# A two-layer trunk with a routed expert stage: first stage, router chain, order of the overflow products, gathers and scatters are rearranged

### What is the reference?

```python
x = x + sliding_window_attention(rms_norm(x, attn_norm), attn_w_qkv, attn_sinks, attn_w_o)
x = x + swiglu(rms_norm(x, ffn_norm), ffn_w_gate, ffn_w_up, ffn_w_down)      # 1024 -> 2816 -> 1024
x = x + pooling_mixer(rms_norm(x, pool_norm), pool_w, pool_scale)            # windows 2, 4, 8, 16
t = rms_norm(x, moe_norm)                                                    # 256 tokens x 1024
logits = t @ w_router                                                        # 8 experts
top_val, top_idx = lax.top_k(logits, 2)
combine = sum(one_hot(top_idx, 8) * softmax(top_val)[..., None], axis=1)
for e in range(8):                                                           # 1024 -> 3584 -> 1024
    x = x + combine[:, e:e + 1] * swiglu(t, w_gate[e], w_up[e], w_down[e])
return rms_norm(x, final_norm)
```

### Which lines change?

- First stage: the norm gains are laid out on the host and come in one transfer into `gains`, without rows and a transpose; the first weight chunk comes in two halves and the queue waits for it before it issues the next; TensorE does 26 transposes of the identity at the start, and the values of tile 0 begin on the first half.
- Router chain: the residual itself is transposed instead of the normed tile, ScalarE copies it out, and the norm's gain is multiplied into the router's weights ahead (`router_ready`); the gap between the two best logits is scaled by `rstd`. The additions of the mixer's result come in halves, and 14 transposes of the identity are put between the products (`keep_busy`).
- Experts: the overflow products of a gate chunk and its up chunk run together behind both, those of two down chunks likewise. `xg` and `disp` have two sides; experts 2 and 3, 4 and 5, 6 and 7 are gathered together with 160 or 192 columns instead of 96 and 96, and the last, unused gather is gone. Expert 0 has no scatter. The transposes of the combination weights move from before the first down chunk to behind it.

```diff
         def _(sp):
             xt = x[0].rearrange("(t p) d -> t p d", p=P)
             sp.dma_start(xres[:, 0, :], xt[0]).then_inc(x_in[0], 16)
-            for i, g in enumerate((attn_norm, ffn_norm, pool_norm, moe_norm)):
-                sp.dma_start(gain_rows[KD * i:KD * i + KD, :],
-                             g[0].rearrange("(k p) -> k p", p=P)).then_inc(rows_in, 16)
+            sp.dma_start(gains[:, :], norm_gains).then_inc(gains_in, 16)
             sp.dma_start(xres[:, 1, :], xt[1]).then_inc(x_in[1], 16)
+            kv, kv_src = stream[C_QKV]
+            sp.dma_start(kv[:, 0:KD // 2, :], kv_src[:, 0:KD // 2, :]).then_inc(kv_half, 16)
+            sp.dma_start(kv[:, KD // 2:KD, :], kv_src[:, KD // 2:KD, :]).then_inc(full[0], 16)
+            sp.wait_ge(full[0], 16)
...
-            pool.wait_ge(pooled, 2 * T)
-            own.step(nc.gpsimd.memset(y[:, :, :], 0.0))
-            own.step(nc.gpsimd.memset(comb[:, :, NIT:NIT + 1], 0.0))
-            own.wait()
-            nc.gpsimd.memset(sc[:, :, :], 0.0).then_inc(zeros_ready, 1)
-
-            pool.wait_ge(zeros_ready, 1)
-            for done, n in ((y_ready, 2), (yx_ready, 2), (sc_ready, 1), (ctr_done, 1), (xadd_done, 4)):
+            pool.wait_ge(down0_done, 5)
+            own.step(nc.gpsimd.memset(ones, 1.0))
+            own.link(nc.gpsimd.memset(upper, 1.0))
+            nc.gpsimd.affine_select(out=upper, in_=upper, compare_op=ALU.is_gt, fill=0.0, base=0,
+                                    pattern=[[1, P]], channel_multiplier=-1).then_inc(tri_ready, 1)
+            nc.gpsimd.memset(comb[:, :, NIT:NIT + 1], 0.0).then_inc(zeros_ready, 1)
...
+            for done, n in ((y_ready, 2), (yx_ready, 2), (sc_ready, 1), (ctr_done, 1), (scat_done, 4), (xadd_done, 8)):
...
             preload(ACT.Sqrt)
-            for q in (2, 3):
-                for t in range(T):
-                    norm(q, t)
+            for t in range(T):
+                norm(2, t)
+            for t in range(T):
+                norm(3, t)
+                for kh in range(2):
+                    act.wait_ge(tr_done, 4 * T + 2 * t + kh + 1)
+                    nc.scalar.activation(rT[:, 4 * kh:4 * kh + 4, t * P:t * P + P],
+                                         bank[2 * t + kh][:, :].rearrange("p (k s) -> p k s", k=4),
+                                         ACT.Copy).then_inc(rT_ready, 1)
             preload(ACT.Exp)
...
-            add_x(0, 4, mix_done, 1)
+
+            def add_mix(t, h):
+                dve.wait_ge(mix_done if h else mixh_done, t + 1)
+                xs = xres[:, t, h * BANK:h * BANK + BANK]
+                if h:
+                    dve.wait_ge(xh_ready, t + 1)
+                nc.vector.tensor_tensor(xs, bank[4 + 2 * t + h][:, :], xs,
+                                        ALU.add).then_inc(x_ready if h else xh_ready, 1)
+
+            add_mix(0, 0)
+            add_mix(0, 1)
+            add_mix(1, 0)
             norm(3, 0)
-            add_x(1, 4, mix_done, 2)
-            keep_hT(0, 3 * KD, 0, 4 * T, rT)
+            add_mix(1, 1)
             norm(3, 1)
-            keep_hT(1, 3 * KD, 0, 4 * T, rT)
 
...
+            def keep_pair(e, half):
+                for b in range(2):
+                    k = 4 * half + 2 * b
+                    dve.wait_ge(gather_done, 2 * e + 2 * half + b + 1)
+                    gained(xg[:, k:k + 2, :], bank[6 + b][:, 0:4 * CAP].rearrange("p (k s) -> p k s", k=2),
+                           3 * KD + k, 2).then_inc(xg_ready, 1)
...
-            dispatch(0)
-
+            dispatch(0, 0)
...
+            nc.vector.tensor_copy(flags[:, :], flagf[:, :]).then_inc(flags_ready, 1)
+            keep_xg(0, 0)
             dve.wait_ge(egate_ready, 1)
             own.link(nc.vector.tensor_scalar(gate2[:, :, 2], gate2[:, :, 1], 1.0, None, ALU.add))
             own.link(nc.vector.reciprocal(gate2[:, :, 2], gate2[:, :, 2]))
...
+                    if j < 2 and (looped or it > 0):
                         scattered(it, j)
-                    if j == 1:
+                    if j == 1 and looped:
                         dve.wait_ge(gather_done, 2 * it + 2)
-                        dispatch(column(it + 1))
-                keep_xg(it + 2)
+                        dispatch(column(it + 1), 0)
+                    elif j == 1 and it == 0:
+                        dve.wait_ge(gather_done, 2)
+                        dispatch(column(1), 1)
+                    elif j == 1 and it % 2 and it < NE - 1:
+                        dve.wait_ge(gather_done, 2 * it + 2)
+                        dispatch(column(it + 1), 0)
+                        dispatch(column(it + 2), 1)
+                pair = not looped and it % 2 == 1 and it < NE - 1
+                if looped:
+                    keep_xg(it + 1, 0)
+                elif it == 0:
+                    keep_xg(1, 1)
                 for b in (1, 3):
+                    if pair:
+                        keep_pair(it + 1, b // 2)
...
             pe.wait_ge(ident_ready, 1)
-            pe.wait_ge(rows_in, 64)
-            nc.tensor.transpose(bank[7][:, 0:4 * KD], gain_rows[:, :],
-                                ident[0:4 * KD, 0:4 * KD]).then_inc(gains_T, 1)
+            for _ in range(26):
+                nc.tensor.transpose(bank[7][:, 0:P], ident[:, :], ident[:, :])
             transposes(0, 0)
+            w = stream[C_QKV][0]
+
+            def values_of(t, ks):
+                for k in ks:
+                    last = mm(bank[7][:, t * KVW:t * KVW + KVW], hT[:, k, t * P:t * P + P],
+                              w[:, k, KVW:2 * KVW], start=k == 0, stop=k == KD - 1)
+                return last
+
+            pe.wait_ge(kv_half, 16)
+            pe.wait_ge(hT_ready, 2)
+            values_of(0, range(KD // 2))
+            chunk_landed(C_QKV)
+            values_of(0, range(KD // 2, KD))
             pe.wait_ge(hT_ready, 2 * T)
-            pe.wait_ge(gains_ready, 1)
-            chunk_landed(C_QKV)
-            w = stream[C_QKV][0]
             for m in range(2):
                 for k in range(KD):
                     last = mm(bank[0][:, m * S:m * S + S], w[:, k, m * P:m * P + P], hT[:, k, :],
                               start=k == 0, stop=k == KD - 1)
             last.then_inc(qkv_done, 1)
-            for t in range(T):
-                for k in range(KD):
-                    last = mm(bank[1][:, t * KVW:t * KVW + KVW], hT[:, k, t * P:t * P + P],
-                              w[:, k, KVW:2 * KVW], start=k == 0, stop=k == KD - 1)
-            last.then_inc(qkv_done, 1)
+            values_of(1, range(KD)).then_inc(qkv_done, 1)
...
+            def keep_busy(n):
+
+                for _ in range(n):
+                    nc.tensor.transpose(bank[7][:, 0:P], ident[:, :], ident[:, :])
+
             pe.wait_ge(nrm_ready, 2 * T + 1)
...
             pool_mix(0, 0)
             pool_mix(1, 0)
+            pe.wait_ge(nrm_ready, 2 * T + 2)
+            pool_mix(1, 1)
             pe.wait_ge(pw_scaled, 1)
...
+            map_groups(0, 0)
+            map_groups(0, 1)
+            map_groups(1, 0)
+            pe.wait_ge(poolT_ready, 2 * T)
+            raw_transposes(0)
+            map_groups(1, 1)
+            pe.wait_ge(router_ready, 1)
+            pe.wait_ge(const_ready, 1)
+            logits(0)
+            raw_transposes(1)
+            keep_busy(4)
+            logits(1)
+            pe.wait_ge(tri_ready, 1)
             pe.wait_ge(mask_ready, 1)
             mm(bank[0][:, 0:NE], upper[:, :], mask[:, 0, :], start=True, stop=True)
             mm(bank[0][:, NE:2 * NE], ones[:, :], mask[:, 0, :], start=True, stop=False)
+            keep_busy(6)
...
             mm(bank[0][:, NE:2 * NE], upper[:, :], mask[:, 1, :], start=False, stop=True).then_inc(rank_done, 1)
...
             mm(bank[1][:, 0:NE], ones[:, :], mask[:, 1, :], start=False, stop=True).then_inc(rank_done, 1)
-
-            def gather(n):
-
-                pe.wait_ge(disp_ready, n)
-                pe.wait_ge(disp_part, n)
+            keep_busy(4)
+
+            def gather(e, side):
...
+            def gather_pair(e, half, second):
+
+                def tokens(n):
+                    for k in range(4 * half, 4 * half + 4):
+                        at = (k % 2) * 2 * CAP
...
+                            last = mm(bank[6 + k % 4 // 2][:, at:at + n], nrm[:, t, k * P:k * P + P],
+                                      disp[:, t, 0:n], start=t == 0, stop=t == 1)
+                        if k % 2:
+                            last.then_inc(gather_done, 1)
+
+                pe.wait_ge(disp_ready, e + 2)
+                pe.wait_ge(disp_part, e + 2)
+                if half:
+                    pe.wait_ge(xg_ready, 2 * e + 2)
+                with pe.If(second > 0):
+                    tokens(2 * CAP)
+                with pe.Else():
+                    tokens(CAP + BASE)
 
...
-                    with pe.If(ext > 0):
-
-                        if j >= 1:
```

(156 more changed lines are left out.)

164 lines of the change are left out of this document (77 added, 87 removed).

### What did one profiled run look like?

The page is one execution under the profiler, slowest core; times in us unless marked ns, Lnnn a source line. Parts: engine busy times, 40 slices in busy tenths (PEclk is TensorE's granted clock), DMA queues, the critical chain, the costliest instruction groups (busy, mean ns, idle before and its releaser), DMA issues.

```text
span 1207.8 us, 15302 instructions
## 1 busy us (share of the span) xinstructions
PE 1176.4 (97%) x6611; PEld 564.5 (47%) x6612; DVE 196.5 (16%) x393; ACT 127.2 (11%) x276; POOL 16.7 (1%) x54
## 2 busy tenths in 40 slices
PE   7999999999999999999999999999999999999996
PEld 5655988874465333334334233433423433343342
DVE  2642000000042210110112011011102101110112
ACT  1342000000021110000011000010100001110002
POOL 1300000000000000000000000000000000000000
PEclk9999999999998999999999999999999999999998
DMA  8425044536563997999999999999999999999991
GB/s 322 168 105 206 3 174 187 237 142 288 212 258 139 366 380 303 397 431 428 433 428 430 427 426 427 434 426 427 433 430 419 432 426 433 429 430 426 429 402 49
DMA packets 18614, 402.93 MB, mean 334 GB/s; under 512 B 3136, under 2 KB 3168, under 8 KB 3936
## 3 DMA queue, kind: packets, MB, share of 16 engines
q1 hardware_dynamic: 18528, 401.67, 79.2%
HBM read 400.61 MB, written 1.05 MB: 333 GB/s over the span
## 4 chain that ended last, share of the span: by engine, by line
PE 96%; DVE 2%; ACT 1%; DMA 1%; issue 0%; SPq 0%; DVEq 0%; ACTq 0%
PE bank L1209 32%; PE bank L1281 16%; PE bank L1075 12%; PE bank L1221 8%; PE bank L1109 6%; PE bank L1294 5%; PE bank L1179 3%; PE bank L980 2%; PE bank L1035 2%; PE bank L1188 1%; PE bank L1252 1%; PE bank L1193 1%; PE bank L964 1%; DMA ring<-attn_w_qkv 1%; PE bank L969 1%; PE bank L994 1%
## 5 line engine op out<-in xcount | busy, mean ns | idle before, releaser
L1209 PE MATMUL bank<-ring,arena 128*64 128x448 f32 x2048 | 394.4, 541 | 0.0
L1209 PEld LDWEIGHTS bank<-ring,arena 128*64 128x64 f32 x2048 | 143.5, 137 | 249.2 <-issue 249.1
L1281 PE MATMUL bank<-ring,arena 128*64 128x512 f32 x896 | 196.7, 594 | 0.0
L1075 PE MATMUL bank<-ring 128*128 128x256 f32 (+1 forms) x768 | 152.8, 362 | 0.0
L1075 PEld LDWEIGHTS bank<-ring 128*128 128x128 f32 x768 | 136.0, 190 | 17.0 <-issue 0.5
L1281 PEld LDWEIGHTS bank<-ring,arena 128*64 128x64 f32 x896 | 62.6, 137 | 127.9 <-issue 127.9
L1221 PE MATMUL bank<-ring,arena 128*32 128x448 f32 x1024 | 102.8, 542 | 0.0
L1109 PE MATMUL bank<-ring,arena 128*128 128x512 f32 x176 | 75.7, 592 | 0.0
L1221 PEld LDWEIGHTS bank<-ring,arena 128*32 128x32 f32 x1024 | 30.0, 109 | 69.8 <-issue 69.8
L857 DVE TENSOR_TENSOR arena<-bank,arena 128x448 f32<-128x448 f32 x32 | 20.0, 625 | 254.2 <-PE bank L1209 254.2
L1294 PE MATMUL bank<-ring,arena 128*32 128x512 f32 x448 | 58.0, 596 | 0.0
(11 more groups left out here) (154 smaller groups left out, 512.3 us busy)
## 6 DMA issues: line engine op xcount, KB each, us to landing
ring<-moe_w_gate SPq DMA_DIRECT2D x32, 3584.0 KB, 19.1
ring<-moe_w_up SPq DMA_DIRECT2D x32, 3584.0 KB, 21.2
ring<-moe_w_down SPq DMA_DIRECT2D x32, 3584.0 KB, 25.3
ring<-attn_w_qkv SPq DMA_DIRECT2D x3, 2048.0 KB, 13.6
ring<-ffn_w_gate SPq DMA_DIRECT2D x2, 3072.0 KB, 10.7
ring<-ffn_w_up SPq DMA_DIRECT2D x2, 3072.0 KB, 10.6
ring<-ffn_w_down SPq DMA_DIRECT2D x2, 3072.0 KB, 14.1
ring<-ffn_w_gate SPq DMA_DIRECT2D x2, 2560.0 KB, 13.5
```

Source lines behind the costliest of these rows:

```text
L1075: last = mm(bank[u % 4][:, half * S + ts.start:half * S + ts.stop], w[:, k, f:f + P], hT[:, k, ts], start=k == 0, stop=k == KD - 1)
L1209: last = mm(bank[2 * (j % 2) + up][64 * h:64 * h + 64, 0:FJ], xg[:, k, 0:BASE], w[:, k, h, :], start=k == 0, stop=k == KD - 1)
L1281: last = mm(bank[2][64 * h:64 * h + 64, :], hg[:, i0 + i, half * BASE:half * BASE + BASE], w[:, i, h * BANK:h * BANK + BANK], start=d == 0 ...
```

### What were the times without the change?

| | before |
|---|---|
| median of 3 runs | 1209.94 us (1209.86 to 1210.7) |
| the profiled execution's own time, and its span | 1209.54 us, 1207.8 us |
| TensorE (PE) busy | 1176.4 us, 97% |
| VectorE (DVE), ScalarE (ACT) busy | 196.5 us, 127.2 us |
| down products (L1281), 32 chunks | 196.7 us |
| gate and up products (L1209), 64 chunks | 394.4 us |
| HBM read | 400.61 MB |
| DMA rate, each of the stretches of 100 us from 550 to 1150 us | 427 to 430 GB/s, DMA engines busy 1.00 |
| DMA rate from 370 to 390 us and from 450 to 470 us | 126 and 242 GB/s |

### What was predicted before the run?

The prediction took TensorE as the limit, 10 to 12 us behind nearly full transfers. Start 4.5 and router 11 us (15.5 us) plus 11.5 us in the experts made 27 us: 1183 us, range 1174 to 1194 us.

### Faster or slower?

The kernel now needs 1.1% less time.

The changed kernel takes 1196.66 us (median of 6, 1192.07 to 1199.79) against 1209.9 us before (1208.93 to 1210.76): a ratio of 0.9888 (0.9863 to 0.9914). That is 13.2 us less. The forecast was 1183 us with a range of 1174 to 1194, so about half of the expected 27 us came.

The account below looks back on a forecast made before the run.

Parts of the forecast that it names:

- a shorter way to the experts: Before the expert stage: 4.5 us at the start and 11 us in the router, 15.5 us moving transfers and TensorE alike.
- Two limits close together, TensorE in front: Expert stage: TensorE never idle, DMA engines full from about 500 us at 427 to 430 GB/s, TensorE finishing later.
- Some 20 us of TensorE work saved in the experts: Experts: one gather gone 4.1 us, three pairs 10.8 us, scatter of zeros 3 us, fewer column-width switches a few more.
- The pairs of gathers: Experts: three gathers of two experts together, each saving about 3.6 us of TensorE time, 10.8 us in all.
- a few: Experts: fewer switches between 64- and 32-column products save TensorE a few us more.
- TensorE is 10 to 12 us behind the transfers: End of expert stage: last weights land near 1176.6 us, TensorE works until about 1196; transfers allow 10 to 12 us saved.
- The extra 1 us: Expert stage: TensorE frees expert 0's slots sooner, so transfers allow about 1 us more.
- 4.5 us from the first stage: Start: loading the first chunk alone gives some 2 us, warm products 2.6 us.
- 11 us from the router: Router, 350.3 to 367.4 us: about 8 us for steps before the top-2, some 9 us less; gather 2 us less.
- Held slots as the danger: Ring of six: gate slot held 9 us longer at four experts, 36 us lost, 1219 us; chance of slower 0.04.

### Why was the prediction right about the two limits and wrong in its sizes?

The forecast of 27 us was the sum of 15.5 us from a shorter way to the experts and 11.5 us inside the expert stage. Both came in at about half, and that makes 13.2 us.

Inside the expert stage, from its first gate product to the end of the span, the time fell from 834.4 to 829.0 us, by 5.4. The cause is that the changed kernel meets the limit of the weight transfers there. With half of the weights' bytes (from the second expert on each transfer brings half of its columns, and the products stay the same) the stage takes 817.0 us and the kernel 1183.5 us, 13.1 us less than with all of them, while the kernel before doesn't move (1209.8 us). That TensorE has time to spare was shown from both sides. With 11.8 us of its work put back (each chunk's overflow products directly behind its base products again) the kernel took 1196.0 us. With about 37 us of it taken out in the middle of the stage (the overflow of the fifth expert, a quarter of 99.7 + 49.7 us) it took 1196.6 us. The changed kernel takes 1196.7 us. The two limits stay close: with the work put back TensorE is the later one again, by 3.3 us at the last chunk. The way to the first gate product gave 9.8 us in the profiled execution of the changed kernel and 5.8 us in that of the kernel with the overflow products put back, which has the same front. The median leaves 13.2 - 5.4 = 7.8 us for it, half of the 15.5.

Point by point:

- **Two limits close together, TensorE in front.** Right. The kernel before doesn't move with half the bytes (1209.8 us against 1210.1 us beside it), and the DMA engines are then only 0.57 busy (550 to 650 us).
- **Some 20 us of TensorE work saved in the experts.** Right to within 3 us, though not in its parts: with half the bytes the stage falls from 834.4 to 817.0 us, by 17.4. The pairs of gathers were taken at 3.6 us saved each. They ran at 5.7 us each, 2.4 us less than two gathers of 4.1, so that all gathers together fell by 10.0 us instead of 14.9. Part of it is that they run with 192 columns where 160 would do: the one pair that ran with 160, where the fifth expert's overflow was left out, took 4.9 us. The overflow in pairs gave 3.1 + 8.3 = 11.4 us of busy time, more than "a few". Against that, TensorE now waits 3.3 us for VectorE ahead of the transposes of the hidden rows, where it didn't before.
- **TensorE is 10 to 12 us behind the transfers, and 1 us more comes from slots that free sooner: 11.5 us.** This failed. TensorE was 8.4 us behind: the last chunk landed at 1180.0 us and its products began at 1188.4 us. The forecast's own figures, 1196 less 1176.6 us less one chunk of 6.1 us, make 13.3 us and not 10 to 12, and both ends of it were misread. The landing was taken from a mean share of the DMA engines in one stretch, but the last chunk, issued at 1151.8 us, took 28.2 us to land, 3.4 us later than that share gives, because the rate fades instead of staying full to the end. And the 6.46 us that TensorE is busy behind 1190 us hold 2.0 us of scatter products; the down products ended at 1194.5 us.
- **The extra 1 us went the other way, because of the pairs.** From the first gate product to the last landing it took 806.6 us before and 807.6 us after. With the overflow products not in pairs it took 805.3 us, 1.3 us less than before and near the forecast's 1 us. Holding the slots for the pairs costs the transfers 2.3 us. The way from the last down product to the end grew as well, from 13.3 to 15.1 us, 1.1 us of it TensorE's own delay ahead of the last scatter (1.93 us against 0.80). That delay was 0.65 to 1.54 us in the other runs with the new expert stage, and why isn't shown. 8.4 us, less 1.0, less 1.8, less 0.2 for the last chunk's products (6.25 us against 6.05), gives the 5.4 us found.
- **4.5 us from the first stage.** Too much for most executions. The dense layer's down products began at 265.9 us before, with a mean granted clock of 1.00 and 0.94 in the first two stretches of 30 us. With the same two clocks they begin 3.3 us earlier in the kernel with the new front alone. In the profiled changed kernel (1.00 and 1.00) it is 5.3 us, and with the overflow not in pairs (0.94 and 0.94) 1.6 us. In that last execution the granted clock from 12 to 14 us is 0.50, the level of 1.2 GHz, after TensorE had stood still from about 7.9 to 10.2 us, and the first 16 products took 5.38 us instead of 3.69. The 26 transposes of the identity ahead of them didn't prevent it. Such differences pass to the end one for one: three kernels with the new expert stage took 829.0, 829.0 and 829.2 us from their first gate product on, while that product started at 363.6, 367.6 and 364.9 us. So the changed kernel's spread of 7.7 us comes at least in part from its first 60 us.
- **11 us from the router.** This failed by more than half, and it is the largest miss. From the end of the down products to the first gate product it took 32.0 us before and 27.5 us after: 4.5 us. First, the forecast took 8 us for the steps up to the two best logits, and set them against the whole 17.1 us up to the gather, which hold 2.8 us of steps behind the logits: from 350.3 to 364.6 us it was 14.3 us, so its own figures make some 6 us and not 9. Second, it took the steps ahead of 350.3 us as given, and they grew: that point, with the mixer's products for the first tile of tokens done, was 8.8 us behind the end of the down products (341.5 us). In the new order the second tile's products and a set of transposes come ahead of it too, and the chain is through them 13.7 us behind the down products (349.8 - 336.1 us). The gather began 22.2 us behind the down products and not 26.0: 3.8 us where 9 were expected. 2.6 us of filler transposes stand on the new chain. Third, the gather took 5.4 us and not 4.1. The granted clock is 0.50 from 356 to 362 us, the level of 1.2 GHz, though TensorE was busy all through, from 350 to 354 us still at 1.00 and then with fillers, small products and the gather. In two executions with a clock of 1.00 from 350 to 370 us (the first or the fifth expert's overflow left out) the gather took 3.8 us and the whole way 25.3 us: 6.7 us less than before, still not 11.
- **Held slots as the danger.** In the size that the forecast named, 9 us at each of four experts, it didn't come: with the overflow not in pairs the time is the same within the spread, the ratio to before 0.9881 (0.9857 to 0.9905) against 0.9888. What came of it are the 2.3 us by which the last chunk lands later.

The rows that show the clock under the fillers and the gather of the changed kernel (busy us by engine, PEclk, DMA share, GB/s):

```profile
356.00:358.00 2.00, 2.00 (x12) 2.00 (x11) 1.27 (x8) 0.22 (x2) 0.00 (x0) 0.50 0.93 401
360.00:362.00 2.00, 2.00 (x11) 2.00 (x11) 0.32 (x1) 0.00 (x0) 0.00 (x0) 0.50 0.05 18
```

The DMA rate that the stage runs into is 427 to 430 GB/s in each stretch of 100 us from 550 to 1150 us, before and after, and 429 to 430 GB/s from 750 to 1050 us with 37 us less of TensorE's work. The Trainium skill, DMA: Bandwidth & Descriptors, "Where 436 GB/s comes from", puts the fabric's ceiling at 435.2 GB/s from 16 ports; the traces agree with a ceiling there, at 430 GB/s over 100 us. Another sentence of that section has the HBM side bind at about 358 GB/s for loads from HBM; here one core loads at 430 GB/s for some 600 us, and the measurement decides.

The last chunk of before landed 3.4 us later than the mean share of the engines would put its last byte (1176.6 us). The Trainium skill, DMA: Bandwidth & Descriptors, "Why a DMA increments its semaphore by 16 and not by 1", has up to 16 engines that finish independently and are all counted; the trace agrees so far as the rate falls step by step, in two microseconds each from 1170 us: 444, 365, 248, 197 and 133 GB/s.

What stays open: which engines are late, since the trace's views don't part them, and why the granted clock falls in some executions of the first stage and of the router and not in others. Nor is it shown why the first 32 products of the kernel before took 9.52 us and the next 32 took 6.91, since the rows give a clock of 1.00 for both. A router chain without the filler transposes wasn't tried, nor were pairs of gathers with 160 columns.

### What carries over to other kernels?

When two limits lie within a few per cent of each other, measure both before sizing a change: halving the bytes of the loads leaves the compute's own time, and leaving out compute where the transfers run full leaves theirs. The distance between them at the end is the landing of the last chunk (issue plus time to landing) against the start of its products, not a mean DMA share. Where the transfers are the limit and run full, only work ahead of that point counts: here some 37 us of products taken out of the first expert gave 23.6 us, and as many out of the fifth nothing. An order of products that saves TensorE time can hold slots longer and so start transfers later; count both, each from the same event.

### What did the runs show of the hardware?

- One core loaded weights at 429 to 430 GB/s in each stretch of 100 us from 550 to 1150 us, with transfers of 3.5 MB that landed 26 to 31 us behind their issue (medians). The rate stayed the same, 429 to 430 GB/s from 750 to 1050 us, when TensorE had some 37 us less to do.
- At the end of the stream the rate fell over some 10 us: 258 GB/s from 1160 to 1170 us, with the last landing at 1171.2 us.
- Gather products with 128 x 128 weights at a granted clock of 1.00 took 117 ns each with 96 columns (3.74 us for 32, the last gather of before), 153 ns with 160 (4.9 us for 32) and 179 ns with 192 (17.2 us for 96): double the columns cost half more.
- TensorE's granted clock stood at 0.50 from 356 to 362 us of the changed kernel although TensorE was busy for all of that time, in part with transposes.
